# Prompt attention: values product on two column halves, four blocks at a time, and half of the row copies on ScalarE

**Trace summary.** How to read it: one execution, slowest core, us unless ns; L and a number is a source line. 1 busy time by engine, 2 the same in 40 slices (tenths; PEclk the granted TensorE clock), 3 DMA queues, 4 the chain that set the end, 5 groups by cost and what they waited for, 6 DMA issues and landing times. The chain is left out here.

```text
span 1353.0 us, 19391 instructions; the slowest of 8 cores (1323.6 to 1353.0 us)
## 1 busy us (share of the span) xinstructions
PE 1070.5 (79%) x7300; PEld 935.3 (69%) x7300; DVE 656.5 (49%) x1485; ACT 540.9 (40%) x1042; POOL 205.7 (15%) x230
## 2 busy tenths in 40 slices
PE   0999799969999993999994735638719998389997
PEld 0999799869889891566662422327718887389996
DVE  3884111323565445788893222232734543255673
ACT  4442110323445534676762212214324554244443
POOL 3441000021121100000003334320034300000000
PEclk9999899989999996899997778868869999699999
DMA  5442121530202104332004989714533430554540
GB/s 142 117 119 78 64 94 47 185 115 21 94 26 103 68 5 128 77 75 60 16 5 118 309 266 283 238 22 86 117 102 74 107 94 6 167 180 156 179 166 33
DMA packets 143206, 146.84 MB, mean 109 GB/s; under 512 B 50234, under 2 KB 117882, under 8 KB 141578
## 3 DMA queue, kind: packets, MB, share of 16 engines
q1 hardware_dynamic: 129226, 100.83, 27.1%
q0 software_dynamic: 9216, 33.56, 7.3%
q10 hardware_dynamic: 4672, 11.22, 2.2%
HBM read 120.49 MB, written 25.09 MB: 108 GB/s over the span
## 5 line engine op out<-in xcount | busy, mean ns | idle before, releaser
L273 PE MATMUL projg_acc<-xh,projg_w_hi 128*128 128x412 f32 (+2 forms) x352 | 124.1, 353 | 10.9 <-POOL projg_w_lo L307 10.9
L274 PE MATMUL projg_acc<-xl,projg_w_hi 128*128 128x412 f32 (+2 forms) x352 | 122.0, 347 | 0.0
L275 PE MATMUL projg_acc<-xh,projg_w_lo 128*128 128x412 f32 (+2 forms) x352 | 121.9, 346 | 0.0
L273 PE MATMUL proj_acc<-xh,proj_w_hi 128*128 128x412 f32 (+2 forms) x256 | 85.4, 334 | 11.8 <-DVE proj_w_lo L307 11.8
L766 PEld LDWEIGHTS pattn_out<-pattn_v,pattn_a 128*128 128x128 f32 x528 | 70.2, 194 | 33.6 <-issue 28.3
L1066 PE MATMUL sattn_zq<-sattn_kvp,sattn_qb 128*32 128x512 f32 (+2 forms) x168 | 29.2, 721 | 74.2 <-DMA sattn_kvp<-out_vb 53.6
L307 POOL TENSOR_TENSOR projg_w_lo<-projg_w_raw,projg_w_hi 128x1024 fp32r<-128x1024 f32 x12 | 37.9, 3160 | 324.4 <-ACT projg_w_hi L303 324.4
L275 PE MATMUL proj_acc<-xh,proj_w_lo 128*128 128x412 f32 (+2 forms) x256 | 85.1, 332 | 0.0
L274 PE MATMUL proj_acc<-xl,proj_w_hi 128*128 128x412 f32 (+2 forms) x256 | 85.0, 332 | 0.0
L237 PE MATMUL rows_acc<-rows_hi,xh 128*128 128x260 f32 x272 | 78.6, 289 | 0.4 <-DVE rows_lo L250 0.4
L273 PE MATMUL finish_acc<-finish_xn_hi,finish_w_hi 128*128 128x272 f32 x256 | 75.0, 293 | 4.9 <-DVE finish_xn_lo L2019 4.9
(11 more groups left out here) (312 smaller groups left out, 2698.2 us busy)
## 6 DMA issues: line engine op xcount, KB each, us to landing
finish_w_raw<-in_w_finish SPq DMA_DIRECT2D x48, 512.0 KB, 4.0
tmp_gdn_kv<-projg_y ACTq DMA_DIRECT2D x8, 1028.0 KB, 5.1
proj_w_raw<-in_w_proj SPq DMA_DIRECT2D x16, 512.0 KB, 4.7
gdn_kv<-tmp_gdn_kv SPq DMA_DIRECT2D x16, 512.0 KB, 4.2
rows_x<-in_x SPq DMA_DIRECT2D x15, 512.0 KB, 4.7
projg_w_raw<-in_w_gdn SPq DMA_DIRECT2D x12, 512.0 KB, 3.7
out_vb<-rows_out SPq DMA_DIRECT2D x16, 260.0 KB, 4.7
out_k<-proj_out SPq DMA_DIRECT2D x4, 1028.0 KB, 4.8
```

The costliest lines, as they stand in the source:

```text
L273: pe.matmul(out, w_hi(c), x_hi(c), start=(c == 0), stop=False)
L274: pe.matmul(out, w_hi(c), x_lo(c), start=False, stop=False)
L275: mm = pe.matmul(out, w_lo(c), x_hi(c), start=False, stop=(c == KC - 1))
```

**Starting point.**

| | us |
|---|---|
| median of 3 runs | 1357.64 |
| lowest, highest | 1352.3, 1414.24 |
| the profiled execution's own time | 1355.2 |
| its span (slowest core; others from 1323.6) | 1353.0 |
| TensorE busy | 1070.5 (79%) |
| VectorE busy | 656.5 (49%) |
| ScalarE busy | 540.9 (40%) |

**Reference program.**

```python
def block(args):
    q_blk, start = args
    z = jnp.einsum('nqhd,nshd->nhqs', q_blk, kf) * scale + bf
    q_pos = q_offset + start + jnp.arange(qb)
    mask = key_pos[None, :] < q_pos[:, None]
    log_1m = jnp.where(mask, jax.nn.log_sigmoid(-z), 0.0)
    log_rest = lax.cumsum(log_1m, axis=3, reverse=True) - log_1m
    a = jnp.where(mask, jnp.exp(jax.nn.log_sigmoid(z) + log_rest), 0.0)
    return jnp.einsum('nhqs,nshd->nqhd', a, vf)
```

**Change tried.** The values product now has the values as weights and the attention weights as the streamed operand: head 0 of a pair writes partitions 0 to 63 of the output and head 1 partitions 64 to 127. The output then stands as it is stored, and the copy out of PSUM and the turn are gone. TensorE does this product for four steps together, at every fourth step, from 8 buffers of weights in place of 3; the PSUM tiles of the scores go from 4 to 6. In a pair's steps 3, 5, ... 15 (28 steps in all) ScalarE copies row 0 in place of VectorE. The clearing of the weight buffers is gone with the full-tile reads that needed it.

```diff
-        t, sp, a = (st.sb(s, [P, 3, 2, OWN]) for s in ("t", "sp", "a"))
-        rows_out = st.sb("rows_out", [P, TILE, P])
-        z = st.psum("z", [P, 4, 2, OWN])
+        t, sp = (st.sb(s, [P, 3, 2, OWN]) for s in ("t", "sp"))
+        a = st.sb("a", [P, NA, 2, OWN])
+        z = st.psum("z", [P, NZ, 2, OWN])
         out = st.psum("out", [P, 2, 512])
-        turned = st.psum("turned", [P, 512])
...
+        by_act = [s % NB >= 3 and s % NB % 2 == 1 for s in range(N)]
...
+        def batch(s):
+
+            return range(max(0, s - 3 - BATCH), min(N, s - 3)) if s % BATCH == 0 else ()
...
-                tiles = [n for n in range(TILE) if c < (n + 1) * P]
-                for n in tiles:
-                    for h, half in enumerate(halves):
-                        o_nh = out[:, i % 2, (n * 2 + h) * SBD:(n * 2 + h + 1) * SBD]
-                        mm = pe.matmul(o_nh, a[:, s % 3, h, n * P:(n + 1) * P], v[:, i % 2, b, half],
-                                       start=(first and h == 0), stop=last, skip_group_check=True)
+                for h, half in enumerate(halves):
+                    mm = pe.matmul(out[half, i % 2, c:OWN], v[:, i % 2, b, half], a[:, s % NA, h, c:],
+                                   start=first, stop=last, skip_group_check=True)
                 mm.then_inc(used, 1)
...
-            for s in range(N + 6):
+            for s in range(ITER):
                 if s < N:
                     score(s)
-                if 4 <= s < N + 4:
-                    apply(s - 4)
                 if 2 <= s < N + 2:
                     carry(s - 2)
-                if s >= NB + 5 and (s - 5) % NB == 0:
-                    turn((s - 5) // NB - 1)
+                for n in batch(s):
+                    apply(n)
...
+            def put_row(s):
+                act.wait_ge(softplus, s + 1)
+                act.wait_ge(carried, s)
+                nc.scalar.activation(sp[0:1, s % 3], z[0:1, (s - 1) % NZ], ACT.Copy, scale=-1.0).then_inc(act_rowed, 1)
...
+                if 2 <= s < N + 2 and by_act[s - 2]:
+                    put_row(s - 2)
                 if s >= 3:
+                    weigh(s - 3)
...
-                if 2 <= s < N + 2:
+                if 2 <= s < N + 2 and not by_act[s - 2]:
                     put_row(s - 2)
```

More of the change, by code:

```diff
@@ L607, in prompt_attention @@
     N = NPAIR * NB
-    TILE = OWN // P
+    NZ, NA, BATCH = 6, 8, 4
     LEFT = 32
@@ L620, in prompt_attention @@
         ident, suffix = consts["ident"], consts["suffix_all"]
-        t, sp, a = (st.sb(s, [P, 3, 2, OWN]) for s in ("t", "sp", "a"))
-        rows_out = st.sb("rows_out", [P, TILE, P])
-        z = st.psum("z", [P, 4, 2, OWN])
+        t, sp = (st.sb(s, [P, 3, 2, OWN]) for s in ("t", "sp"))
+        a = st.sb("a", [P, NA, 2, OWN])
+        z = st.psum("z", [P, NZ, 2, OWN])
         out = st.psum("out", [P, 2, 512])
-        turned = st.psum("turned", [P, 512])
         bias_in, ones_set, bias_spread, bias_set, k_cleared = (st.sem(s) for s in (
             "bias_in", "ones_set", "bias_spread", "bias_set", "k_cleared"))
-        k_first_in, q_scaled, v_cleared, a_cleared = (st.sem(s) for s in ("k_first_in", "q_scaled", "v_cleared", "a_cleared"))
+        k_first_in, q_scaled, v_cleared = (st.sem(s) for s in ("k_first_in", "q_scaled", "v_cleared"))
         q_in, k_in, v_in, gate_in, stored = ([st.sem(f"{s}{b}") for b in range(2)] for s in (
@@ L631, in prompt_attention @@
         scores, bounded, grown, logs = (st.sem(s) for s in ("scores", "bounded", "grown", "logs"))
-        rowed, carried, weights = (st.sem(s) for s in ("rowed", "carried", "weights"))
-        used, drawn, turned_out, gated = (st.sem(s) for s in ("used", "drawn", "turned_out", "gated"))
+        softplus, dve_rowed, act_rowed, carried, weights = (st.sem(s) for s in (
+            "softplus", "dve_rowed", "act_rowed", "carried", "weights"))
+        used, gated = (st.sem(s) for s in ("used", "gated"))
         block = st.block()
@@ L650, in masked, with ended @@
             return (c, d, LEFT + c + 1 + SEQ - OWN - BK * b) if b >= NB - 3 else (c, c, 0)
+        by_act = [s % NB >= 3 and s % NB % 2 == 1 for s in range(N)]
+        nth = [sum(b == by_act[s] for b in by_act[:s + 1]) for s in range(N)]
+        row_done = lambda s: (act_rowed if by_act[s] else dve_rowed, nth[s])
+        def batch(s):
+            return range(max(0, s - 3 - BATCH), min(N, s - 3)) if s % BATCH == 0 else ()
+        def ended(s):
+            return [i for i in range(NPAIR) if (i + 1) * NB - 1 in batch(s)]
+        ITER = N + 3 + 2 * BATCH
         rows = lambda i: slice(i * P, (i + 1) * P)
@@ L715, in _ @@
                 pool.memset(v[0:1, i % 2], 0.0).then_inc(v_cleared, 1)
[L717 to L722, removed]
         @block.tensor
@@ L727, in _ @@
             pe.wait_ge(bias_in, 16)
-            pe.matmul(turned[:, 0:SBH], ones_row[:, 0:P], bias_row[:], start=True, stop=True).then_inc(bias_spread, 1)
+            pe.matmul(out[:, 1, 0:SBH], ones_row[:, 0:P], bias_row[:], start=True, stop=True).then_inc(bias_spread, 1)
             def score(s):
@@ L737, in score @@
                     pe.wait_ge(q_scaled, i + 1)
-                if s >= 4:
-                    pe.wait_ge(weights, s - 3)
-                pe.matmul(z[:, s % 4, :, c:], k[:, i % 2, b], q[:, i % 2, :, c:], start=True, stop=True).then_inc(scores, 1)
+                if s >= NZ:
+                    pe.wait_ge(weights, s - NZ + 1)
+                pe.matmul(z[:, s % NZ, :, c:], k[:, i % 2, b], q[:, i % 2, :, c:], start=True, stop=True).then_inc(scores, 1)
             def carry(s):
@@ L745, in carry @@
                 m, d, at = masked(s)
-                pe.wait_ge(rowed, s + 1)
-                mm = pe.matmul(z[:, s % 4, :, c:], suffix[:], sp[:, s % 3, :, c:], start=False, stop=True, skip_group_check=True)
+                pe.wait_ge(softplus, s + 1)
+                pe.wait_ge(*row_done(s))
+                mm = pe.matmul(z[:, s % NZ, :, c:], suffix[:], sp[:, s % 3, :, c:], start=False, stop=True, skip_group_check=True)
                 if d > m:
-                    mm = pe.matmul(z[:, s % 4, :, m:d], ident[:], unseen[:, at:at + d - m].rearrange("p (h c) -> p h c", h=1)
+                    mm = pe.matmul(z[:, s % NZ, :, m:d], ident[:], unseen[:, at:at + d - m].rearrange("p (h c) -> p h c", h=1)
                                    .to_broadcast([P, 2, d - m]), start=False, stop=True, skip_group_check=True)
@@ L757, in apply @@
                     pe.wait_ge(v_cleared, i + 1)
+                    if i == 1:
+                        pe.wait_ge(bias_set, 1)
                 if first and i >= 2:
-                    pe.wait_ge(drawn, i - 1)
+                    pe.wait_ge(gated, i - 1)
                 pe.wait_ge(weights, s + 1)
-                tiles = [n for n in range(TILE) if c < (n + 1) * P]
-                for n in tiles:
-                    for h, half in enumerate(halves):
-                        o_nh = out[:, i % 2, (n * 2 + h) * SBD:(n * 2 + h + 1) * SBD]
-                        mm = pe.matmul(o_nh, a[:, s % 3, h, n * P:(n + 1) * P], v[:, i % 2, b, half],
-                                       start=(first and h == 0), stop=last, skip_group_check=True)
-                mm.then_inc(used, 1)
[L770 to L778, removed]
-            for s in range(N + 6):
+                for h, half in enumerate(halves):
+                    mm = pe.matmul(out[half, i % 2, c:OWN], v[:, i % 2, b, half], a[:, s % NA, h, c:],
+                                   start=first, stop=last, skip_group_check=True)
+                mm.then_inc(used, 1)
+            for s in range(ITER):
                 if s < N:
                     score(s)
-                if 4 <= s < N + 4:
-                    apply(s - 4)
                 if 2 <= s < N + 2:
                     carry(s - 2)
-                if s >= NB + 5 and (s - 5) % NB == 0:
-                    turn((s - 5) // NB - 1)
+                for n in batch(s):
+                    apply(n)
         @block.scalar
@@ L814, in weigh @@
                 act.wait_ge(carried, s + 1)
-                if s % NB < NB - 1:
-                    act.wait_ge(rowed, s + 2)
-                if s >= 3:
[L819 to L833, removed]
+                if s % NB < NB - 1 and not by_act[s + 1]:
+                    act.wait_ge(*row_done(s + 1))
+                if s >= NA:
+                    act.wait_ge(used, s - NA + 1)
+                nc.scalar.activation(a[:, s % NA, :, c:], z[:, s % NZ, :, c:], ACT.Exp, scale=row_scale[:, 0:1]).then_inc(weights, 1)
+            def put_row(s):
+                act.wait_ge(softplus, s + 1)
+                act.wait_ge(carried, s)
+                nc.scalar.activation(sp[0:1, s % 3], z[0:1, (s - 1) % NZ], ACT.Copy, scale=-1.0).then_inc(act_rowed, 1)
+            scale_q(0)
+            for s in range(N + 3):
+                if 2 <= s < N + 2 and by_act[s - 2]:
+                    put_row(s - 2)
+                if s >= 3:
```

(34 more changed lines are left out.)

**Outcome.** New time over old: 1.0078, so slower.

| | kernel before | changed kernel |
|---|---|---|
| median, us (20 runs each) | 1353.77 | 1362.93 |
| lowest, us | 1346.92 | 1357.89 |
| ratio of the undisturbed runs | 1 | 1.0078 [1.0057, 1.0099] |
| prompt attention, mean of 8 cores, us | 186.0 | 199.7 |

The kernel became slower by 0.8%, about 10.6 us. Before, it lay between 183.9 and 189.0 us on the eight cores, after between 198.5 and 201.8. On the slowest core of each profiled execution (core 0 before, core 6 after) it went from 188.5 to 199.9 us, and the whole span from 1353.0 to 1365.1.

What follows compares the result with a forecast made beforehand. ScalarE was to bound at 2.3 us a block; with 0.25 for the batch, 2.55 replaces 2.62 over 68 blocks (5 us). Adding 4 us at pair ends and 3.0 of waiting gives 12: 1357.6 to about 1345, range 1325 to 1363.

Steps and rivals of the forecast that it cites:

- TensorE has the least slack before the change, at 2.62 us a block: Prompt attention: TensorE busy 44.0 of 45 us, VectorE 40.2, ScalarE 32.1; scores cost 0.86 us, values and carry 1.76.
- The two column halves run at once, 0.43 us per block: Values product on TensorE: 0.85 us one after the other, 0.43 at once; TensorE falls to about 2.2 us a block.
- VectorE gives 28 copies away, ScalarE takes them and becomes the bound at 2.3 us: Row copies: 28 of 0.68 us (19 us) leave VectorE; ScalarE needs near 4.5 us for two blocks.
- The batch costs 1.0 us per four blocks: TensorE: 1.7 us of values before the next scores, about 0.5 us spare; charged 0.25 us per block.
- Copies and turns at the pairs' ends go, 4 us: Pair ends: the copies out of PSUM and the turns vanish, about 1 us each, 4 us saved.
- The first values no longer hold up the carry, 3 us: Start of prompt attention: the carry behind the first values no longer waits, saving 3.0 us.
- The danger named, a granted clock falling to half in the gaps,: TensorE: 2.2 us per block doubles over a third of blocks, 41 us, 1399 us; slower by over 2% given 0.08.

**Why the prediction was wrong.**

The forecast was 1345 us, 12 us faster than 1357.6, with a range of 1325 to 1363. Over 20 runs the changed kernel took 1362.9 us against 1353.8 before, ratio 1.0078 [1.0057, 1.0099]. The direction was wrong. That 1362.9 still lies inside the range is owed to the width of the range and not to the reasoning.

**The main cause.** In the prompt attention TensorE issues the scores of a step only two steps ahead of the carry, the product that brings in the sum over the blocks already passed. So the steps wait for each other in a closed loop: row copy, carry, next scores, their reading by VectorE (`bound`), and the row copy of the next step but one. The change puts more into that loop: four steps of values in one piece between a carry and the next scores, and row copies that stand on ScalarE behind the exponential and the logarithm of the following step. The stage went from 186.0 to 199.7 us (mean of eight cores). With the new form of the product, one step at a time and all row copies on VectorE, it took 187.2 us; the ScalarE rows on top made it 194.6, the batch of four on top of the form 195.4, both 199.7. So 12.5 of the 13.7 us come from the batch and the ScalarE rows. VectorE's wait for scores rose from 14.1 to 47.1 us. Issuing the scores one step earlier in the changed kernel, and nothing else, brought that wait to 8.8 us, the stage to 177.6 us and the ratio to 0.990. Batch and ScalarE rows still cost 7.6 us at that lead, so the short lead explains a part of their price and not all.

Point by point:

- *TensorE has the least slack before the change, at 2.62 us a block.* It was busy 44.0 of 45 us, so that stood. What the prediction passed over is the waiting loop. With the new form alone, VectorE row, carry, values, scores, bound and the row after next took 5.35 us for two steps, or 2.67 each, and the stage did not get shorter (187.2 us, ratio 0.9978 [0.9943, 1.0013]), although TensorE had less to do. The diff also moves the values: from between scores and carry, outside this loop, to between carry and next scores, inside it, where they take 0.58 of the 5.35 us. With the values back in their old place the loop would take about 4.77 us for two steps, an estimate from the same rows; no run tried it.

- *The two column halves run at once, 0.43 us per block.* Half right. Sixteen records of 256 columns took 1.88 us in the batch, where the rate of full-width records (512 columns in 0.43 us) would give 3.44. The Trainium skill, page "TensorEngine Tiling (Array Packing)", section "Key Properties", says that different tiles can run their loads and products in parallel, and this trace agrees. But a product of one step by itself stood 0.58 to 0.59 us before the next scores, not 0.43, and the scores behind it and the carry ahead of it took 0.96 and 0.95 us, where 0.86 was seen for both with no half-width record beside them. The Trainium skill says in the same section of that page that a change of tiling mode drains TensorE; the extra 0.1 us at each change of width fits that, though no run isolates it. TensorE's work came to 2.50 us a step when scores were early and nothing else bound, not 2.2.

- *VectorE gives 28 copies away, ScalarE takes them and becomes the bound at 2.3 us.* The work was costed rightly: the copy took 0.57 us on ScalarE, and the three steps between two batches averaged 2.3 to 2.4 us. But ScalarE did not become a bound by being busy (32.5 of 45 us). A row copied by VectorE needs nothing from ScalarE beyond the softplus of its own step. On ScalarE it waits behind the exponential and logarithm of the following step, and those wait for bound, scores and the earlier carry. With values one step at a time, that loop took 5.59 us for two steps, 2.80 each, more than the 2.61 before. This term was missing from the sum. It is the first step that failed, and it was worth 7.4 us of the stage.

- *The batch costs 1.0 us per four blocks.* Mis-sized. The forecast took 1.7 us of values in one piece and 0.5 us of spare TensorE time, which leaves 1.2, and charged 1.0. The batch took 1.88 us, VectorE then idled 2.25 us for its scores, and a batch step lasted 3.96 to 4.76 us where its neighbours took 2.1 to 2.7. Four steps came to 11.2 to 11.7 us, against 10.4 before and 10.2 forecast. There was no store of finished scores to live on, because with a lead of two the next scores are queued behind the very carry that waits for the last row; six PSUM tiles do not help while the order of issue stays. This is the second step that failed: on top of the form it was worth 8.2 us, on top of form and ScalarE rows 5.1, the clock told of below included.

- *Copies and turns at the pairs' ends go, 4 us.* They brought almost nothing there. A pair takes 44.7 us from weights to weights before and 45.6 to 45.9 with the new form alone, some 0.05 us a step of which is the longer full step; the last three steps around a pair's end took 7.95 us before and 7.78 with the form alone, nothing like 1 us less. What did come is the end of the last pair, 1.2 us (2.7 us before, 1.5 in the changed kernel, from last weights to gate).

- *The first values no longer hold up the carry, 3 us.* The wait went, but it had not been 3 us everywhere: it was 0.3 to 3.8 us on the eight cores before and at most 0.6 after. On three cores of eight, the slowest among them, the first pair took 50.0 to 50.5 us before, on the other five 45.5 to 46.2, and in the changed kernel 45.9 to 47.5. So this gain, about 4 us, came on three cores. On the slowest of them it is more than the wait itself, since the granted clock was 0.50 from 547 to 552 us, right behind the wait.

- *The danger named, a granted clock falling to half in the gaps,* came about, but small. After the first pair seven of the eight cores of the changed kernel had one to three places of a few us at about 0.5, and none had one before. The second head pair took 49.3 us on the three cores without such a place in it and 50.6 to 51.2 on the five others, the third pair 49.9 and 50.8 to 51.0. So a pair with such a place took 1.0 to 1.9 us more, some 1.8 us of the 13.7 in the mean of the cores (an estimate from the lengths of the pairs), where 41 us were feared. On the one core without any the stage still took 198.8 us.

What stays open: how much of the 4.7 us that the batch still costs with scores three ahead is the delayed carry itself, since a batch also stands before the next carry. The early scores were not tried with the old form of the product, so their gain of 17 us on the new form cannot be split further. And the new form with the values left ahead of the carry was not tried either.

**What to carry to other kernels.**

Before moving work off a busy engine in a software pipeline, trace one closed loop (here: row, carry, next scores, bound, next row but one) and divide it by the number of steps that it spans; if that is near the present step length, freed engine time buys little, and what is inserted in the loop lengthens the step: here 2.61 us before, 2.67 with the new form alone (its values now inside the loop), 2.80 with ScalarE rows on top. Compare also the order of issue in a diff, and not only the work. More buffers give slack only if the order of issue uses them: six tiles with scores two ahead lost 0.8%, and the same kernel with scores three ahead gained 1.0%. A batch right before the operation that everyone waits for delays them all; where it would cost least was not tried here.

**What the runs showed of the hardware.**

At clock 1.00, a carry of 512 columns took 0.86 us from start to start between two scores products, and 0.95 when a half-width product followed. Scores took 0.96 us behind a half-width product, and 0.86 in the kernel before, where no product is of half width. That the change of width costs this is not shown: the carry of the kernel before took 0.92 us behind its 64-column products. Two half-width products ran side by side in 32-bit floats: 4096 columns in 1.88 us instead of 3.44. A TensorE busy 36.5 of 45 us kept a granted clock of 1.00 over that stretch. In the stretch before it, with 36.9 of 45 us busy, the clock was 0.96, and behind a wait of 2.01 us two full-width products took 1.63 and 1.91 us.
